# Attention order in a hybrid encoder trunk: the second logit product of a pair moved behind the first value product

### What does this kernel compute?

```python
# layer 0: Fourier mixer + differential attention, layer 1: gated mixer; an FFN behind each
logits = jnp.einsum('bqhjd,bkhjd->bhjqk', qi, k)              # j = 0, 1: two maps, d = 64
p = jax.nn.softmax(logits + bias[None, :, None], axis=-1)     # (B, H, 2, Qb, S)
a = p[:, :, 0] - lam * p[:, :, 1]
return jnp.einsum('bhqk,bkhe->bqhe', a, v)                    # e = 128; 4 heads, S = 4096
```

### What was edited?

The second logit product of a pair goes behind the first value product. In most iterations the order was L(G+2) L(G+3) V(G-1) side V(G) and becomes L(G+2) V(G-1) L(G+3) side V(G). An iteration that has two side pieces gets its first one ahead of V(G-1), and its second one still comes last. The waits and the work are the same.

```diff
             for c in range(256):
                 G = 2 * c
+                two = any(row[1] == 0 for row in SIDE_AT.get(c, ()))
                 if c < 255:
                     logit(G + 2)
+                side_slot(c, 0)
+                if c % 16 != 0:
+                    times_value(G - 1)
+                if c < 255:
                     logit(G + 3)
-                two = any(row[1] == 0 for row in SIDE_AT.get(c, ()))
-                side_slot(c, 0)
-                if c % 16 == 0:
+                if not two:
                     side_slot(c, 1)
-                    times_value(G)
-                elif c % 16 == 15:
-                    times_value(G - 1)
-                    times_value(G)
-                    if not two:
-                        side_slot(c, 1)
+                times_value(G)
+                if c % 16 == 15:
                     times_value(G + 1)
-                else:
-                    times_value(G - 1)
-                    if not two:
-                        side_slot(c, 1)
-                    times_value(G)
                 if two:
                     side_slot(c, 1)
```

### What did one profiled run look like?

One profiled execution on the slowest core, in us unless ns is written; L12 is line 12 of the kernel. 1 busy time (PEld: TensorE's weight loads), 2 busy tenths in 40 slices (PEclk: granted clock), 3 DMA queues, 4 the chain that ended last, 5 costly groups with the idle time before them and its releaser, 6 DMA issues.

```text
span 1935.6 us, 34545 instructions; the slowest of 8 cores (1924.8 to 1935.6 us)
## 1 busy us (share of the span) xinstructions
PE 1846.6 (95%) x12879; PEld 1007.2 (52%) x12879; DVE 812.3 (42%) x1760; ACT 899.9 (46%) x1215; POOL 123.5 (6%) x164
## 2 busy tenths in 40 slices
PE   5799999999989998999999999999999999999998
PEld 3576555576556665544444444444454444444443
DVE  3774545555546667722222221323554222222246
ACT  3564888888888887613100113046762131011121
POOL 0000000000000000012100110010011120001100
PEclk8899999999999999999999999999999999999999
DMA  9424311000432002277810654142033875036513
GB/s 232 122 73 78 93 45 35 7 2 7 133 97 97 14 25 50 38 108 109 120 23 12 87 66 67 21 67 43 12 44 48 126 104 83 1 44 85 69 66 120
DMA packets 137185, 129.36 MB, mean 67 GB/s; under 512 B 9792, under 2 KB 116544, under 8 KB 137024
## 3 DMA queue, kind: packets, MB, share of 16 engines
q0 software_dynamic: 112544, 69.22, 26.2%
q1 hardware_dynamic: 24336, 57.69, 9.4%
q10 hardware_dynamic: 144, 0.26, 0.0%
HBM read 187.97 MB, written 8.39 MB: 101 GB/s over the span
## 4 chain that ended last, share of the span: by engine, by line
PE 85%; ACT 5%; issue 4%; DVE 3%; DMA 3%; SPq 0%; DVEq 0%; ACTq 0%; POOL 0%; POOLq 0%
PE psum L759 31%; PE psum L777 15%; PE psum L631 11%; PE psum L614 6%; PE psum L815 3%; PE psum L788 3%; PE psum L796 2%; PE psum L684 2%; ACT arena L988 2%; PE psum L676 2%; PE psum L670 1%; DMA arena<-w_in 1%; PE psum L680 1%; PE psum L485 1%; PE psum L466 1%
## 5 line engine op out<-in xcount | busy, mean ns | idle before, releaser
L759 PE MATMUL psum<-arena 128*128 128x512 bf16 x2816 | 610.6, 379 | 1.4 <-DVE arena L1307 1.4
L759 PEld LDWEIGHTS psum<-arena 128*128 128x128 bf16 x2816 | 275.3, 98 | 330.9 <-issue 1.5
L1011 ACT ACTIVATE arena<-psum 128x512 f32<-128x512 f32 x176 | 104.8, 597 | 498.3 <-PE psum L759 486.9
L631 PE MATMUL psum<-arena 128*128 128x129 bf16 x4096 | 316.2, 221 | 1.6 <-DVE arena L1276 1.4
L1430 DVE TENSOR_TENSOR arena<-psum,arena 128x512 bf16<-128x512 f32 x176 | 121.4, 692 | 456.4 <-PE psum L759 452.6
L777 PE MATMUL psum<-arena 128*128 128x512 bf16 x1408 | 309.7, 380 | 0.0
L631 PEld LDWEIGHTS psum<-arena 128*128 128x128 bf16 x4096 | 253.2, 98 | 100.0 <-issue 69.5
L984 ACT ACTIVATE arena<-psum 128x1024 bf16<-128x1024 f32 x244 | 243.1, 1022 | 65.9 <-PE psum L615 60.3
L777 PEld LDWEIGHTS psum<-arena 128*128 128x128 bf16 x1408 | 137.3, 98 | 162.5 <-issue 2.2
L614 PE MATMUL psum<-arena 64*128 64x512 bf16 x512 | 177.2, 383 | 33.3 <-ACT arena L988 18.9
L988 ACT ACTIVATE arena<-psum,arena 128x1024 bf16<-128x1024 f32 x168 | 179.3, 1112 | 36.6 <-PE psum L615 33.4
(11 more groups left out here) (153 smaller groups left out, 1566.2 us busy)
## 6 DMA issues: line engine op xcount, KB each, us to landing
arena<-w POOLq DMA_DIRECT2D x88, 512.0 KB, 7.4
arena<-x SPq DMA_DIRECT2D x48, 512.0 KB, 8.7
arena<-w POOLq DMA_DIRECT2D x44, 256.0 KB, 8.7
arena<-dft SPq DMA_DIRECT2D x8, 1024.0 KB, 5.6
out<-arena SPq DMA_DIRECT2D x15, 512.0 KB, 2.8
arena<-wown SPq DMA_DIRECT2D x8, 576.0 KB, 4.5
arena<-wfo SPq DMA_DIRECT2D x8, 512.0 KB, 7.1
arena<-w_uv POOLq DMA_DIRECT2D x4, 1024.0 KB, 14.1
```

The lines of the kernel that those rows point to most:

```text
L631: i = mm(psum[:, c0:c0 + 129], lhsT=Pb[G % 4][:, idx * 128:(idx + 1) * 128], rhs=Vp[h // 2][:, kt, h % 2, 0:129], start=(pos == 0 and idx ...
L759: i = mm(bank(b), lhsT=w13[sl][:, w, kk, (j % 2) * 128:(j % 2 + 1) * 128], rhs=hnT_[:, kk, ts], start=(kk == 0), stop=(kk == 7))
L1011: nc.scalar.activation(out=sil[s % 2], in_=bank(banks.of("u0", l, blk, j, tc)), func=AF.Silu).then_inc(*ev_act.up("u0", l, blk, j, tc))
```

### What were the times without the change?

| | |
|---|---|
| time, median of 3 runs (lowest, highest) | 2017.66 us (1936.21, 2202.58) |
| profiled execution: time / span of its slowest core | 1937.31 us / 1935.6 us |
| mean granted TensorE clock, by core | 0.987 to 0.992 |
| busy: PE / DVE / ACT | 1846.6 (95%) / 812.3 (42%) / 899.9 (46%) us |
| chain that ended last: PE / ACT / issue / DVE / DMA | 85% / 5% / 4% / 3% / 3% |
| of it L631 / L614 | 11% / 6% |

### What did the forecast say?

TensorE, working in order and partly stalled on ScalarE, was taken to bound the attention. From 1936 us, 53 us of waiting removed and 44 us of changes added gave 9 us less, 1927 us, range 1900 to 2020 us.

### What happened to the run time?

Change in run time: +0.34%.

The kernel with the new order takes 1943.8 us (median of 7 runs, 1943.0 to 1946.5). Its ratio to the kernel before is 1.0034, 95% interval 1.0023 to 1.0044: slower by about 6.6 us. Some executions of these kernels, like two of the three of before given above, take 2 to 16% longer, with a lower granted clock on one half of the cores or both where it is on record, so all times and ratios here are taken from the others (1936 to 1941 us for the kernel before).

A forecast was written before the change was run, and what follows sets the result against it.

The forecast's parts named there:

- 53 us of waiting removed: In the attention, TensorE's waiting for ScalarE before second logit products, counted as removable by the new order: 53 us.
- 44 us of shape changes added: On TensorE in the attention, one more change in each direction per pair, 0.17 us, 44 us over 256 pairs.
- That the waiting is real and sits between the two logit products: In the attention, the second logit product waits for the buffer the exponential still reads, holding up work behind it.
- How much waiting there was: Weight loads of L614 waited 0.42 us a pair, 0.13 of it normal; 0.29 us, 75 us over 256 pairs, ScalarE's.
- That most of it would go and nothing come back: In the attention, 0.45 us of value work ahead removes most waiting, 53 us; pairs with little side work keep theirs.
- Its rival, that the stalls merely move and the changes are paid in full: Stalls set by ScalarE's pace move elsewhere, added changes cost fully: 1980 us; slower by over 2% had chance 0.15.
- The cost of a change: On TensorE, 0.08 us from values to a logit product and 0.09 us back, 0.17 us a pair.
- That the cost lies in going between 64-row and 128-row matmuls: On TensorE in the attention, each change between 64-row logit and 128-row value matmuls costs something, 0.08 or 0.09 us.
- That the sum could be read as a small gain: For the whole kernel, 53 us removed and 44 us added make 9 us less; within 2% had chance 0.70.

### Why was the prediction wrong?

It forecast 9 us faster (53 us of waiting removed, 44 us of shape changes added); the kernel became 6.6 us slower, and its attention 7.7 us longer. The mechanism was right in both terms, and both were mis-sized, each to the favourable side: 41 us of waiting went instead of 53, and the changes cost 49 us instead of 44.

**Main cause of the outcome.** The new order puts 239 more changes between 64-row and 128-row matmuls in each direction on TensorE. With every exponential covering only 512 of its 1024 columns, so that ScalarE holds TensorE up hardly anywhere, the attention took 579.3 us in the old order and 628.1 us in the new: 48.8 us, 0.20 us for one change there and back. Against this the new order removes waiting for ScalarE worth 41 us: halving the exponentials freed 49.6 us in the old order (628.9 to 579.3) and only 8.5 us in the new (636.6 to 628.1). 48.8 - 41.1 = 7.7 us.

**That the waiting is real and sits between the two logit products: right.** Before, the distance between them was above its 0.23 us by 51.8 us in sum; after, only 3.0 us of it is left.

**How much waiting there was: over-read.** The prediction read 75 us of waiting from the idle time of the weight-load queue, with 0.13 us a pair taken as normal, and counted 53 us as removable. The starts of the matmuls show 51.8 us. Idle time before a weight load isn't all lost time. With the exponentials halved the same group still idled 33.8 us in 222 pairs (0.15 us a pair), though only 2.8 us of waiting was left between logit products. The larger part: an undisturbed weight load of the second logit product starts 0.10 us ahead of its matmul (338.83 against 338.93 us in the kernel before; 0.13 us in the mean of such pairs), and where the product had waited over 0.3 us only 0.03 us ahead, so the first 0.10 us that it comes late delays nothing. In the kernel before, the weight load (PEld) and the matmul of such a product:

```profile
338.83 0.09 PEld L614 LDWEIGHTS psum<-arena 64*128 64x128 bf16 x1
338.93 0.38 PE L614 MATMUL psum<-arena 64*128 64x512 bf16 x1
```

The distances between matmul starts were there to be summed. That 53 us came close to the 49 us that did go from between the two products was luck: 75 us was too much, and the part of it that was taken to be removable too little.

**That most of it would go and nothing come back: half wrong, and the step that was furthest off.** What the 53 us became is 41 us. 49 us went from between the logit products, but about 7 us of waiting for ScalarE came back in other places: the distances elsewhere grew by 10.6 us (20.7 to 31.3), and by 3.7 us (20.4 to 24.1) with halved exponentials, where ScalarE holds up hardly anything. The prediction left only pairs with little side work waiting, and had no term for the product and the exponential behind it coming later, now that 0.45 us of values stand ahead. Its rival, that the stalls merely move and the changes are paid in full (1980 us), is excluded: 7 of 49 us moved.

**The cost of a change: right in kind, 15% too small.** 0.08 + 0.09 = 0.17 us was the difference between 0.55 and 0.47 us (values to a logit product and to side work) and between 0.32 and 0.23 us (a logit product to values and to another). Measured over the stage it is 0.20 us. The rows were read rightly, but as the medians show they don't carry over: the 0.47 us are of values that stand behind a logit product, and the 0.55 us of values behind side work. In the median of all cores with halved exponentials, values behind side work take 0.549 us to a logit product, values behind a logit product 0.560 us to one and 0.464 us to side work; and a logit product takes 0.312 us to values as the second of two but 0.322 us when it stands alone. Times 239 pairs 0.20 us is 48.8 us, 4.8 us more than the 44 us that were put in for 256 pairs, half of the gain that was forecast.

**That the cost lies in going between 64-row and 128-row matmuls: shown.** With logit products over all 128 rows, which changes what they compute and leaves the attention with no 64-row matmul, the new order was faster than the old by 14.3 us of attention (1950 to 1952 against 1966 to 1973 us for the kernel). Whether it is the row count or the running side by side of the two 64-row matmuls, no run separates. The Trainium skill, "TensorEngine Tiling (Array Packing)", Key Properties, says that changing the tiling mode, not just the tile, drains TensorE. It gives no figure. The runs here agree in that each such change costs time, 0.10 us in each direction (0.32 against 0.22 us behind a logit product, 0.55 against 0.45 us ahead of one); a drain itself no trace shows.

**That the sum could be read as a small gain.** It was a difference of two terms near 50 us, each known to 10 or 20%, so its sign was open. The chances (0.70 for within 2%) said this, the sum did not. Where the terms differ in size by iteration the sign can be chosen: with the new order only in the 58 iterations that had waited over 0.3 us each, the kernel took 1926 to 1929 us (ratio 0.9933, 0.9899 to 0.9966); with it only in 166 others, 1950 to 1952 us.

What stays open is why the 7 us came back. They are spread over the distances to logit products, to values and to side work, and no run isolates a cause.

### What carries over to other kernels?

Keep matmuls that use part of the array's rows next to each other: here each change to full-row matmuls and back cost 0.20 us, as much as two 64-row matmuls save by running side by side (0.23 us in place of 0.43). Break such a run only where the wait it hides is longer, which the distances between matmul starts show iteration by iteration; here waits of over 0.3 us were enough. When a forecast is the difference of two large terms, sum each over the stage instead of scaling one pair of rows, or call the sign open.

### What did the runs show of the hardware?

A pair of 64-row matmuls of 512 columns takes 0.23 us of TensorE when another such pair follows (330.66 to 330.89 us with halved exponentials), 0.32 us when 128-row work follows, and in addition 128-row values take 0.55 us up to such a pair but 0.45 us up to a 128-row one. A 64-row pair alone between 128-row matmuls thus costs 0.32 + 0.10 = 0.42 us, and the same product as two 128-row matmuls 0.43 us (331.08 - 330.64 = 0.44 us by the rows of the kernel with all rows): side by side, the pair gains almost nothing unless others like it are its neighbours. The stage agrees: in the new order the attention took 636.6 us with 64-row pairs and 642.2 us with 128-row ones, 0.01 us a product.

A weight load that is held up by a semaphore loses its lead over its matmul (0.13 us in the mean of undisturbed second logit products, 0.03 us where they waited over 0.3 us), so idle time summed before weight loads overstates what TensorE lost: 72 us before the second products, against 51.8 us between the matmul starts.
